# Second feed-forward, first chunk: token tiles stationary instead of weight columns, and a transposition of its hidden units

## Chip, cores and metric

The kernel runs on one core of a Trainium2 chip (trn2). The metric is the device time of one execution in microseconds (us); several executions are taken and their median is given. A profiled execution gives the rows quoted below; all times in rows count from the start of its span.

## What is computed

Two transformer blocks in float32 on 256 tokens of width 1024. The change touches only the feed-forward part of the second block:

```python
h2 = _rmsnorm(x, norm2_w) * (1.0 + scale2) + shift2
ffn = jnp.dot(jax.nn.silu(jnp.dot(h2, w_ffn_gate)) * jnp.dot(h2, w_ffn_up), w_ffn_down)
x = x + gate2 * ffn
```

with `w_ffn_gate` and `w_ffn_up` 1024 x 2816 and `w_ffn_down` 2816 x 1024. Before it stand the first block, the second block's attention and retention, and their output projection; after it one last norm.

## The kernel before

**Split products.** Every float32 operand of a large product is written as an upper part that TensorE multiplies in one pass (type fp32r) and the rest: weights as `w_hi` and `w_lo`, rows as `xT_hi` and `xT_lo` (or `sT_hi` and `sT_lo`). A product is the sum of three: hi by hi, hi by lo, lo by hi. ScalarE (ACT) makes the upper part of each weight unit, VectorE (DVE) the lower one.

**Units.** Weights come in units of 128 partitions x 2 contraction tiles x 512 columns, in `raw`. ACT copies a unit to `w_hi` when its load has landed and when the PE has finished with the unit four before it (`SPLIT = 4` slots; semaphore `units_used`); DVE then writes `w_lo` (semaphore `lo_done`). ACT and DVE each execute strictly in the order in which their code is written, so a wait in one instruction holds back all that stand behind it. `split_to(u)` splits all units up to u at that place of the code; in the loop of the feed-forward `ffn_split(q)` does it for one unit, two units ahead of the PE (`FFN_AHEAD = 2`).

**Chunks.** The 2816 hidden units are 11 chunks of 256. A chunk needs four gate-and-up units (kp 0 to 3, each 256 gate columns beside 256 up columns, over 2 of the 8 contraction tiles) and two units of `w_ffn_down`. The first chunk's four units are `U_FN` to `U_FN + 3`. From `U_FNL = U_FN + 4` on, the PE runs `two_chunks`, five times two halves of six units e: e 0 to 3 are the next chunk's gate and up, e 4 and 5 the down product of the chunk before, whose result is added up in banks 4 to 7 of PSUM.

**The first chunk** is written apart, because the second tile of 128 tokens is normed late. Weights are stationary (128 of the columns at a time) and tokens move: `unit_T2_first` multiplies by the first 128 tokens (upper and lower parts together, 256 columns moving, L1814), `unit_T2_second` by the second 128 (L1823) and adds the `w_lo` products over all 256 tokens (L1825). Banks 0 and 1 then hold the gate part with hidden units on partitions, banks 2 and 3 the up part, each with its minor products beside it in columns 256 to 511. Between kp 2 and kp 3 of the first tile stand 16 products that norm and transpose the second tile (`normed_rows`, L2131). ACT modulates the result, DVE splits it into `xT` (L1390, L1391) and signals each pair of contraction tiles with `affine_lo`.

**The hidden units.** ACT copies the minor products (`ffn_minor`, L967), DVE adds them (`ffn_hidden`, L1629, semaphore `ffn_sums`), ACT takes tanh (L972), DVE makes silu(gate) times up (L1632, L1634), ACT rounds it into `sT_hi` (`ffn_hi`, L958) and DVE takes the rest into `sT_lo` (`ffn_lo`, L1621). Hidden units are then already on partitions, as the down product needs them. For the first chunk all of this stands between `split_to(U_FN + 3 + FFN_AHEAD)`, which splits the second chunk's units e 0 and e 1, and the loop, whose first splits are e 2 and e 3 (L987 on ACT, L1643 on DVE). The second chunk's products go to the same banks 0 to 3 (`unit_T2`, L1777 and L1780) and wait for `ffn_sums` there.

Of the kernel before, what the change touches and what calls it, by code (L numbers as in the profile page):

```python
# [15 lines left out]
SEQ = 256  # L16
# [43 lines left out]
def constants():  # L60
# [79 lines left out]
    "ada_rows": "PE: the first norm's shift and scale summed over the partitions", "ada_rows_2": "PE: the second norm's", "ada_rows_out": "ACT: their copy", "ada_cols": "PE: as columns",  # L140
    "mod_1": "DVE: columns of the first norm", "mod_2": "DVE: columns of the second norm",

    "ffn_minor": "ACT: copies of the minor products of a chunk's gate and up part", "ffn_sums": "DVE: a chunk's gate (odd counts) and up part (even) out of their banks", "ffn_tanh": "ACT: tanh(gate / 2)", "ffn_silu": "DVE: twice silu", "ffn_hid": "DVE: twice the hidden units",     "ffn_hi": "ACT: upper halves", "ffn_lo": "DVE: lower halves", "ffn_out": "PE: the output's banks", "out_gated": "DVE: units of w_out times the gate's columns", "down_gated": "DVE: units of w_ffn_down times the gate's columns", "y_scaled": "ACT: parts of the output scaled",
    "out_weighted": "DVE: a part of the residual times final_norm_w_2",
}

# [25 lines left out]
def build(nc, x, p, g_mix, w_in, b_forget, swa_sinks, w_br_swa, w_br_fox, w_mix_out, g_mlp, w_ff1, w_ff2,  # L172
# [87 lines left out]
    with ExitStack() as ctx:  # L260
# [5 lines left out]
        def sem(name):  # L266
            return sems[name]
# [295 lines left out]
        def _(act):  # L563
# [408 lines left out]
                nc.scalar.activation(ffn_act[:, par, :], ffn_gate[:, par, :], ACT.Tanh, scale=0.5).then_inc(sem("ffn_tanh"), 1)  # L972

            split_to(U_FN + 3 + FFN_AHEAD)
            ffn_minor(0, FF_CHUNKS + 1, U_FN + 4)
            ffn_tanh(0, 1)
            ffn_hi(0, 1)
            def ffn_two_chunks(i, last):
                def ffn_split(q):
                    u = U_FNL + q  # L980
                    per = 64 if len(st.loads[u]) == 2 else 32
                    if q in (4, 5, 10, 11) or last and q in (12, 13):
                        act.wait_ge(sem("down_gated"), i * 4 + {4: 1, 5: 2, 10: 3, 11: 4, 12: 5, 13: 6}[q])
                    else:
                        act.wait_ge(landed[st.slot[u]], i * per + st.landed[u])
                    act.wait_ge(units_used, i * 12 + (u - SPLIT + 1))
                    nc.scalar.activation(w_hi[:, u % SPLIT, :, :], raw[:, st.slot[u], :, :], ACT.Copy).then_inc(hi_done, 1)  # L987

                for half in range(2):
                    for q in range(FFN_AHEAD, 4 + FFN_AHEAD):  # L990
                        ffn_split(6 * half + q)
                    ffn_minor(1 - half, i * 2 + (FF_CHUNKS + half + 2), i * 12 + (U_FNL + 6 * half + 4))
                    ffn_tanh(1 - half, i * 4 + (2 * half + 3))
                    for q in range(4 + FFN_AHEAD, 6 + FFN_AHEAD):
                        ffn_split(6 * half + q)
                    ffn_hi(1 - half, i * 2 + (half + 2))

            with act.Fori(0, FN_LAST) as i:
                ffn_two_chunks(i, False)
# [22 lines left out]
        def _(dve):  # L1022
# [601 lines left out]
            def ffn_hidden(par, count, minor):  # L1624

                for i, v in enumerate((ffn_gate, ffn_hid)):
                    v = v[:, par, :].rearrange("p (k n) -> p k n", k=2)
                    dve.wait_ge(sem("ffn_minor"), minor + i)
                    nc.vector.tensor_tensor(v, B[:, 2 * i:2 * i + 2, 0:SEQ], v, ALU.add).then_inc(sem("ffn_sums"), 1)  # L1629
                dve.wait_ge(sem("ffn_tanh"), count)  # L1630
                a = ffn_act[:, par, :]
                nc.vector.scalar_tensor_tensor(a, a, 1.0, ffn_gate[:, par, :], ALU.add, ALU.mult).then_inc(sem("ffn_silu"), 1)  # L1632
                dve.wait_ge(sem("ffn_silu"), count)
                nc.vector.tensor_tensor(ffn_hid[:, par, :], ffn_hid[:, par, :], a, ALU.mult).then_inc(sem("ffn_hid"), 1)  # L1634

            split_to(U_FN + 3 + FFN_AHEAD)
            ffn_hidden(0, 1, 1)
            ffn_lo(0, 1)
            def ffn_two_chunks(i, last):
                def ffn_split(q):  # L1640
                    u = U_FNL + q
                    dve.wait_ge(hi_done, i * 12 + (u + 1))
                    nc.vector.tensor_tensor(w_lo[:, u % SPLIT, :, :], raw[:, st.slot[u], :, :],  # L1643
                                            w_hi[:, u % SPLIT, :, :].bitcast(F32), ALU.subtract).then_inc(lo_done, 1)

                def gate_down(q):

                    u = U_FNL + q
                    dve.wait_ge(landed[st.slot[u]], i * (64 if len(st.loads[u]) == 2 else 32) + st.landed[u])
                    v = raw[:, st.slot[u], :, :]  # L1650
                    nc.vector.tensor_tensor(v, v, gate_b[:, 1, :].rearrange("p (h n) -> p h n", h=2), ALU.mult).then_inc(sem("down_gated"), 1)

                for half in range(2):
                    for q in range(FFN_AHEAD, 4 + FFN_AHEAD):
                        ffn_split(6 * half + q)
                        if q < 4:
                            gate_down(6 * half + q + 2)
                        elif last and half:
                            gate_down(6 * half + q + 2)
                    ffn_hidden(1 - half, i * 2 + (half + 2), i * 4 + (2 * half + 3))  # L1660
                    ffn_split(6 * half + 4 + FFN_AHEAD)
                    if last and half:
                        ffn_lo(1 - half, i * 2 + (half + 2))
                        ffn_split(6 * half + 5 + FFN_AHEAD)
                    else:
                        ffn_split(6 * half + 5 + FFN_AHEAD)
                        ffn_lo(1 - half, i * 2 + (half + 2))
# [43 lines left out]
        def _(pe):  # L1711
# [54 lines left out]
                        m.then_inc(sem("first_bank"), 1)  # L1766
                m.then_inc(units_used, 1)

            def unit_T2(u, x2, kt0, first, last, sums=None, free=None):

                s = u % SPLIT
                for i in range(4):
                    if free is not None and i % 2 == 0:
                        pe.wait_ge(sem(sums), free + i // 2)
                    cols = slice(i * P, (i + 1) * P)
                    for kk in range(2):
# [28 lines left out]
                            first and kk == 0, last and kk == 1)  # L1805
                return m

            def unit_T2_first(u, x2, kt0, first):

                s = u % SPLIT  # L1810
                for i in range(4):
                    cols = slice(i * P, (i + 1) * P)
                    for kk in range(2):
                        nc.tensor.matmul(B[:, i, :].rearrange("p (e n) -> p e n", e=2)[:, :, 0:P], w_hi[:, s, kk, cols],  # L1814
                                         x2[:, kt0 + kk, :, 0:P], start=first and kk == 0, stop=False)

            def unit_T2_second(u, x2, kt0, last, tiles=range(4)):

                s = u % SPLIT
                for i in tiles:  # L1820
                    cols = slice(i * P, (i + 1) * P)
                    for kk in range(2):
                        nc.tensor.matmul(B[:, i, :].rearrange("p (e n) -> p e n", e=2)[:, :, P:2 * P], w_hi[:, s, kk, cols],  # L1823
                                         x2[:, kt0 + kk, :, P:2 * P], start=False, stop=False)
                        m = nc.tensor.matmul(B[:, i, SEQ:2 * SEQ], w_lo[:, s, kk, cols], x2[:, kt0 + kk, 0, :], start=False,  # L1825
                                             stop=last and kk == 1)
                    if last and i == 1:
                        m.then_inc(sem("first_bank"), 1)
# [437 lines left out]
            for kp in range(4):  # L2266
# [84 lines left out]
```

## Time and profile before

| | us |
|---|---|
| median of 3 executions | 822.38 (822.33 to 822.6) |
| profiled execution | 822.93 |
| its span | 821.3 |
| PE busy in it | 811.9 (99%) |
| DVE busy | 629.0 (77%) |
| ACT busy | 463.1 (56%) |

PE's busy time counts overlapping, pipelined matmuls, so it is not a measure of its pace; the start of one matmul to the start of the next is. The profiled execution lies 0.55 us over the median, and 1.6 us of its time lie outside the span.

### The profile page before, as it was taken

The numbers are of one execution on the slowest core, as the hardware profiler recorded it, in microseconds if no ns is written. First come the engines' busy times: TensorE is split into PE (matmuls) and PEld (weight loads), VectorE is DVE, ScalarE is ACT, GpSimd is POOL, SyncE is SP. The second block draws the span as 40 slices with busy tenths as digits, with TensorE's granted clock in tenths as the row PEclk, the third lists the DMA queues.
The fourth block names the chain that finished last, engine by engine and source line by source line (L and its number), as shares of the span: only waits on it lengthen the run. The fifth ranks groups of instructions, "written<-read, shape, count | busy, mean of one in ns | idle before, by whom it ended". The sixth has DMA issues, their size and how long they took to land.

```text
span 821.3 us, 12286 instructions
## 1 busy us (share of the span) xinstructions
PE 811.9 (99%) x4272; PEld 678.1 (83%) x4272; DVE 629.0 (77%) x959; ACT 463.1 (56%) x745; POOL 61.9 (8%) x89
## 2 busy tenths in 40 slices
PE   9999999999999999999999999999999999999996
PEld 7897778898888888877978877888888888888885
DVE  5567777687888898878878996556796877677776
ACT  6658765466555555568544456446346654455444
POOL 2100000110011110301410000010000000000000
PEclk9999999999999999999999999999999999999998
DMA  9867435779999998643965564554554666655641
GB/s 295 280 191 244 142 120 184 256 271 406 338 344 335 322 333 327 191 121 105 260 226 142 166 219 137 171 154 154 180 156 126 201 190 208 199 175 172 208 132 52
DMA packets 89212, 173.15 MB, mean 211 GB/s; under 512 B 6552, under 2 KB 37000, under 8 KB 89040
## 3 DMA queue, kind: packets, MB, share of 16 engines
q1 hardware_dynamic: 83008, 142.56, 53.7%
q0 software_dynamic: 6000, 29.93, 10.5%
q8 instruction: 27, 0.44, 0.2%
q14 instruction: 17, 0.14, 0.1%
q10 hardware_dynamic: 160, 0.07, 0.0%
HBM read 170.42 MB, written 1.06 MB: 209 GB/s over the span
## 4 chain that ended last, share of the span: by engine, by line
PE 94%; DVE 2%; issue 1%; DMA 1%; ACT 1%; SPq 0%; POOLq 0%; POOL 0%; ACTq 0%; DVEq 0%
PE B L1714 19%; PE B L1716 19%; PE B L1715 19%; PE B L1777 15%; PE B L1780 8%; PE B L1857 2%; PE B L1792 2%; PE B L1887 2%; PE B L1865 1%; PE B L1878 1%; PE B L2131 1%; PE B L1795 1%; DVE w_lo L1037 1%; DMA h<-in_x_dram 1%; PE B L1823 0%
## 5 line engine op out<-in xcount | busy, mean ns | idle before, releaser
L1037 DVE TENSOR_TENSOR w_lo<-raw,w_hi 128x1024 fp32r<-128x1024 f32 (+3 forms) x154 | 184.8, 1210 | 47.4 <-ACT w_hi L574 45.7
L1714 PE MATMUL B<-w_hi,xT 128*128 128x512 f32 (+3 forms) x536 | 209.4, 391 | 0.0
L574 ACT ACTIVATE w_hi<-raw 128x1024 fp32r<-128x1024 f32 (+3 forms) x154 | 157.4, 1029 | 88.1 <-PE B L1716 74.1
L1716 PE MATMUL B<-w_hi,xT 128*128 128x512 f32 (+3 forms) x536 | 204.5, 381 | 0.0
L1715 PE MATMUL B<-w_lo,xT 128*128 128x512 f32 (+3 forms) x536 | 204.1, 381 | 0.0
L1714 PEld LDWEIGHTS B<-w_hi,xT 128*128 128x128 f32 x536 | 100.7, 188 | 20.7 <-issue 2.2
L1716 PEld LDWEIGHTS B<-w_hi,xT 128*128 128x128 f32 x536 | 100.6, 188 | 19.7
L1715 PEld LDWEIGHTS B<-w_lo,xT 128*128 128x128 f32 x536 | 100.9, 188 | 17.4
L1777 PE MATMUL B<-xT,w_hi 128*128 128x512 f32 x320 | 100.5, 395 | 0.0
L987 ACT ACTIVATE w_hi<-raw 128x1024 fp32r<-128x1024 f32 x60 | 62.2, 1055 | 42.5 <-PE B L1780 30.9
L1307 DVE TENSOR_TENSOR w_lo<-raw,w_hi 128x1024 fp32r<-128x1024 f32 x56 | 67.2, 1221 | 21.7 <-ACT w_hi L792 20.8
L1714 PE MATMUL B<-w_hi,sT 128*128 128x512 f32 (+1 forms) x201 | 78.9, 393 | 0.0
L1643 DVE TENSOR_TENSOR w_lo<-raw,w_hi 128x1024 fp32r<-128x1024 f32 x60 | 72.5, 1220 | 7.6 <-ACT w_hi L987 7.6
L1715 PE MATMUL B<-w_lo,sT 128*128 128x512 f32 (+1 forms) x201 | 77.9, 387 | 0.0
L1716 PE MATMUL B<-w_hi,sT 128*128 128x512 f32 (+1 forms) x201 | 77.9, 387 | 0.0
L792 ACT ACTIVATE w_hi<-raw 128x1024 fp32r<-128x1024 f32 x56 | 57.6, 1055 | 34.7 <-PE B L1780 30.2
L1780 PEld LDWEIGHTS B<-xT,w_lo 128*128 128x128 f32 x320 | 60.1, 188 | 14.1
L1777 PE MATMUL B<-sT,w_hi 128*128 128x512 f32 x224 | 70.3, 395 | 0.0
L1780 PE MATMUL B<-xT,w_lo 128*128 128x256 f32 x320 | 62.9, 278 | 0.0
L1315 DVE SCALAR_TENSOR_TENSOR Z<-Z,small 128x1536 f32<-128x1536 f32 x28 | 50.8, 1813 | 0.0
L1780 PEld LDWEIGHTS B<-sT,w_lo 128*128 128x128 f32 x224 | 42.1, 188 | 9.9
L1777 PEld LDWEIGHTS B<-xT,w_hi 128*128 128x128 f32 x320 | 49.4, 189 | 0.9 <-DVE Z L1629 0.2
(273 smaller groups left out, 1070.1 us busy)
## 6 DMA issues: line engine op xcount, KB each, us to landing
raw<-in_w_in_dram SPq DMA_DIRECT2D x79, 512.0 KB, 3.8
raw<-in_w_ff_dram SPq DMA_DIRECT2D x64, 512.0 KB, 7.4
Z<-in_w_ada_dram POOLq DMA_DIRECT2D x32, 768.0 KB, 7.5
raw<-in_w_ffn_gate_dram SPq DMA_DIRECT2D x44, 256.0 KB, 3.3
raw<-in_w_ffn_up_dram SPq DMA_DIRECT2D x44, 256.0 KB, 3.9
raw<-in_w_ffn_down_dram SPq DMA_DIRECT2D x20, 512.0 KB, 4.4
raw<-in_w_mix_out_dram SPq DMA_DIRECT2D x8, 512.0 KB, 3.8
raw<-in_w_ple_gate_dram SPq DMA_DIRECT2D x8, 512.0 KB, 4.5
```

The costliest lines, as they stand in the source:

```text
L574: nc.scalar.activation(w_hi[:, u % SPLIT, :, 0:n], raw[:, st.slot[u], :, 0:n], ACT.Copy).then_inc(hi_done, 1)
L792: nc.scalar.activation(w_hi[:, u % SPLIT, :, :], raw[:, st.slot[u], :, :], ACT.Copy).then_inc(hi_done, 1)
L987: nc.scalar.activation(w_hi[:, u % SPLIT, :, :], raw[:, st.slot[u], :, :], ACT.Copy).then_inc(hi_done, 1)
L1037: nc.vector.tensor_tensor(w_lo[:, u % SPLIT, :, 0:n], raw[:, st.slot[u], :, 0:n], w_hi[:, u % SPLIT, :, 0:n].bitcast(F32), ALU.subtract).t ...
L1307: nc.vector.tensor_tensor(w_lo[:, u % SPLIT, :, :], raw[:, st.slot[u], :, :], w_hi[:, u % SPLIT, :, :].bitcast(F32), ALU.subtract).then_in ...
L1315: nc.vector.scalar_tensor_tensor(ada_acc[:, 1536 * q:1536 * (q + 1)], ada_raw[:, q, :], silu_now, ada_acc[:, 1536 * q:1536 * (q + 1)], ALU ...
L1643: nc.vector.tensor_tensor(w_lo[:, u % SPLIT, :, :], raw[:, st.slot[u], :, :], w_hi[:, u % SPLIT, :, :].bitcast(F32), ALU.subtract).then_in ...
L1714: nc.tensor.matmul(bank, xh, wh, start=start, stop=False)
L1715: nc.tensor.matmul(bank, xh, wl, start=False, stop=False)
L1716: return nc.tensor.matmul(bank, xl, wh, start=False, stop=stop)
L1777: nc.tensor.matmul(B[:, i, :], w_hi[:, s, kk, cols], x2[:, kt0 + kk, :, :].rearrange("p e n -> p (e n)"), start=first and kk == 0, stop=False)
L1780: m = nc.tensor.matmul(B[:, i, SEQ:2 * SEQ], w_lo[:, s, kk, cols], x2[:, kt0 + kk, 0, :], start=False, stop=last and kk == 1)
```

## The change

The first chunk's products are turned round: 128 tokens are stationary and a unit's 512 columns (256 gate, 256 up) move. `rows_by_upper` multiplies a tile of tokens, upper and lower part, by `w_hi`; `rows_by_lower` multiplies the upper part by `w_lo`. Bank t (0 and 1) then holds tokens of tile t on partitions, gate in columns 0 to 255 and up in 256 to 511, with all three products already added. No minor products are copied. ACT and DVE work per tile of tokens straight from the bank: tanh, silu, times up, with semaphore `first_evac` per tile. The second chunk's e 0 takes its banks in the order 2, 3, 0, 1. After e 1 the PE transposes the first chunk's hidden units into bank 4 (`first_T`, four transposes of 128 x 128), and only from there do ACT and DVE make `sT_hi` and `sT_lo`. Counts of `ffn_sums`, `ffn_minor`, `ffn_tanh`, `ffn_silu`, `ffn_hid` and `first_bank` are adapted to the missing first round. No DMA is changed. The diff, without those counts and the list of semaphore names:

```diff
@@ -972,9 +972,14 @@
     nc.scalar.activation(ffn_act[:, par, :], ffn_gate[:, par, :], ACT.Tanh, scale=0.5).then_inc(sem("ffn_tanh"), 1)
 
 split_to(U_FN + 3 + FFN_AHEAD)
-ffn_minor(0, FF_CHUNKS + 1, U_FN + 4)
-ffn_tanh(0, 1)
-ffn_hi(0, 1)
+for t in range(TILES):
+    if t == 0:
+        act.wait_ge(sem("first_rows"), 1)
+    else:
+        act.wait_ge(units_used, U_FN + 4)
+    nc.scalar.activation(ffn_act[:, 0, SEQ * t:SEQ * (t + 1)], B[:, t, 0:SEQ], ACT.Tanh, scale=0.5).then_inc(sem("ffn_tanh"), 1)
+act.wait_ge(sem("first_T"), 1)
+nc.scalar.activation(sT_hi[:, 0:2, :], B[:, 4, :].rearrange("p (k n) -> p k n", k=2), ACT.Copy).then_inc(sem("ffn_hi"), 1)
 def ffn_two_chunks(i, last):
     def ffn_split(q):
         u = U_FNL + q
...
@@ -1627,15 +1632,22 @@
         v = v[:, par, :].rearrange("p (k n) -> p k n", k=2)
         dve.wait_ge(sem("ffn_minor"), minor + i)
         nc.vector.tensor_tensor(v, B[:, 2 * i:2 * i + 2, 0:SEQ], v, ALU.add).then_inc(sem("ffn_sums"), 1)
-    dve.wait_ge(sem("ffn_tanh"), count)
+    dve.wait_ge(sem("ffn_tanh"), count + 1)
     a = ffn_act[:, par, :]
     nc.vector.scalar_tensor_tensor(a, a, 1.0, ffn_gate[:, par, :], ALU.add, ALU.mult).then_inc(sem("ffn_silu"), 1)
-    dve.wait_ge(sem("ffn_silu"), count)
+    dve.wait_ge(sem("ffn_silu"), count + 1)
     nc.vector.tensor_tensor(ffn_hid[:, par, :], ffn_hid[:, par, :], a, ALU.mult).then_inc(sem("ffn_hid"), 1)
 
 split_to(U_FN + 3 + FFN_AHEAD)
-ffn_hidden(0, 1, 1)
-ffn_lo(0, 1)
+for t in range(TILES):
+    a = ffn_act[:, 0, SEQ * t:SEQ * (t + 1)]
+    dve.wait_ge(sem("ffn_tanh"), t + 1)
+    nc.vector.scalar_tensor_tensor(a, a, 1.0, B[:, t, 0:SEQ], ALU.add, ALU.mult).then_inc(sem("ffn_silu"), 1)
+    dve.wait_ge(sem("ffn_silu"), t + 1)
+    nc.vector.tensor_tensor(ffn_hid[:, 0, SEQ * t:SEQ * (t + 1)], B[:, t, SEQ:2 * SEQ], a, ALU.mult).then_inc(sem("first_evac"), 1)
+dve.wait_ge(sem("ffn_hi"), 1)
+nc.vector.tensor_tensor(sT_lo[:, 0:2, :], B[:, 4, :].rearrange("p (k n) -> p k n", k=2), sT_hi[:, 0:2, :].bitcast(F32),
+                        ALU.subtract).then_inc(sem("ffn_lo"), 1)
 def ffn_two_chunks(i, last):
     def ffn_split(q):
         u = U_FNL + q
...
@@ -1766,11 +1778,14 @@
             m.then_inc(sem("first_bank"), 1)
     m.then_inc(units_used, 1)
 
-def unit_T2(u, x2, kt0, first, last, sums=None, free=None):
+def unit_T2(u, x2, kt0, first, last, sums=None, free=None, order=range(4)):
 
     s = u % SPLIT
-    for i in range(4):
-        if free is not None and i % 2 == 0:
+    for i in order:
+        if sums == "first_evac":
+            if i < 2:
+                pe.wait_ge(sem(sums), i + 1)
+        elif free is not None and i % 2 == 0:
             pe.wait_ge(sem(sums), free + i // 2)
         cols = slice(i * P, (i + 1) * P)
         for kk in range(2):
...
@@ -1805,29 +1820,19 @@
                 first and kk == 0, last and kk == 1)
     return m
 
-def unit_T2_first(u, x2, kt0, first):
+def rows_by_upper(u, kt0, t, first):
 
     s = u % SPLIT
-    for i in range(4):
-        cols = slice(i * P, (i + 1) * P)
-        for kk in range(2):
-            nc.tensor.matmul(B[:, i, :].rearrange("p (e n) -> p e n", e=2)[:, :, 0:P], w_hi[:, s, kk, cols],
-                             x2[:, kt0 + kk, :, 0:P], start=first and kk == 0, stop=False)
-
-def unit_T2_second(u, x2, kt0, last, tiles=range(4)):
+    for kk in range(2):
+        for i, rows in enumerate((xT_hi, xT_lo)):
+            nc.tensor.matmul(B[:, t, :], rows[:, kt0 + kk, rows_of(t)], w_hi[:, s, kk, :], start=first and kk == 0 and i == 0, stop=False)
+
+def rows_by_lower(u, kt0, t, last):
 
     s = u % SPLIT
-    for i in tiles:
-        cols = slice(i * P, (i + 1) * P)
-        for kk in range(2):
-            nc.tensor.matmul(B[:, i, :].rearrange("p (e n) -> p e n", e=2)[:, :, P:2 * P], w_hi[:, s, kk, cols],
-                             x2[:, kt0 + kk, :, P:2 * P], start=False, stop=False)
-            m = nc.tensor.matmul(B[:, i, SEQ:2 * SEQ], w_lo[:, s, kk, cols], x2[:, kt0 + kk, 0, :], start=False,
-                                 stop=last and kk == 1)
-        if last and i == 1:
-            m.then_inc(sem("first_bank"), 1)
-    if 3 in tiles:
-        m.then_inc(units_used, 1)
+    for kk in range(2):
+        m = nc.tensor.matmul(B[:, t, :], xT_hi[:, kt0 + kk, rows_of(t)], w_lo[:, s, kk, :], start=False, stop=last and kk == 1)
+    return m
 
 def last_unit(u, xh, xl, kt0, banks):
 
...
@@ -2270,16 +2275,23 @@
         normed_rows(h, 1, (5, 7))
     pe.wait_ge(sem("affine_lo"), 8 + kp + 1)
     pe.wait_ge(hi_done, U_FN + kp + 1)
-    unit_T2_first(U_FN + kp, xT, 2 * kp, kp == 0)
+    rows_by_upper(U_FN + kp, 2 * kp, 0, kp == 0)
 for kp in range(2):
     pe.wait_ge(sem("affine_lo"), 12 + kp + 1)
+    rows_by_upper(U_FN + kp, 2 * kp, 1, kp == 0)
     pe.wait_ge(lo_done, U_FN + kp + 1)
-    unit_T2_second(U_FN + kp, xT, 2 * kp, False)
-for tiles in ((0, 1), (2, 3)):
-    for kp in (2, 3):
-        pe.wait_ge(sem("affine_lo"), 12 + kp + 1)
-        pe.wait_ge(lo_done, U_FN + kp + 1)
-        unit_T2_second(U_FN + kp, xT, 2 * kp, kp == 3, tiles)
+    for t in range(TILES):
+        m = rows_by_lower(U_FN + kp, 2 * kp, t, False)
+    m.then_inc(units_used, 1)
+for kp in (2, 3):
+    pe.wait_ge(lo_done, U_FN + kp + 1)
+    m = rows_by_lower(U_FN + kp, 2 * kp, 0, kp == 3)
+m.then_inc(sem("first_rows"), 1)
+for kp in (2, 3):
+    pe.wait_ge(sem("affine_lo"), 12 + kp + 1)
+    rows_by_upper(U_FN + kp, 2 * kp, 1, False)
+    m = rows_by_lower(U_FN + kp, 2 * kp, 1, kp == 3)
+    m.then_inc(units_used, 1)
 def two_chunks(i, opens, last=False):
 
     for half in range(2):
...
@@ -2288,9 +2300,14 @@
             if e == 4:
                 pe.wait_ge(sem("ffn_lo"), i * 2 + (half + 1))
             pe.wait_ge(lo_done, i * 12 + (u + 1))
-            if e < 4:
-                unit_T2(u, xT, 2 * e, e == 0, e == 3, "ffn_sums", i * 4 + (2 * half + 1) if e == 0 else None)
-            else:
+            if opens and half == 0 and e == 0:
+                unit_T2(u, xT, 0, True, False, "first_evac", None, (2, 3, 0, 1))
+            elif e < 4:
+                unit_T2(u, xT, 2 * e, e == 0, e == 3, "ffn_sums", i * 4 + (2 * half - 1) if e == 0 else None)
+            if opens and half == 0 and e == 1:
+                pe.wait_ge(sem("first_evac"), TILES)
+                transposes((4,), lambda t, k: ffn_hid[:, 0, t * SEQ + k * P:t * SEQ + (k + 1) * P], "first_T")
+            if e >= 4:
                 unit_wide(u, sT_hi, sT_lo, 2 * half + e - 4, acc, opens and half == 0 and e == 4, False,
                           7 if last and half and e == 5 else None)
 
```

On PE, the first chunk from the norm's products of the second tile on, before (the names are bank <- moving or stationary operands, and in brackets the semaphores waited for):

```order
2223 L2131 MATMUL B<-rstd_id,h 128x128 x7
2224 L1814 MATMUL B<-xT,w_hi 128x2x128 [waits hi_done,affine_lo]
2225 L1814 MATMUL B<-xT,w_hi 128x2x128 x7
2226 L1823 MATMUL B<-xT,w_hi 128x2x128 [waits lo_done,affine_lo]
2227 L1825 MATMUL B<-xT,w_lo 128x256
2228 L1823 MATMUL B<-xT,w_hi 128x2x128
```

and after:

```order
2223 L2136 MATMUL B<-rstd_id,h 128x128 x7
2224 L1828 MATMUL B<-w_hi,xT 128x512 [waits hi_done,affine_lo]
2225 L1828 MATMUL B<-w_hi,xT 128x512 x3
2226 L1828 MATMUL B<-w_hi,xT 128x512 [waits affine_lo]
2227 L1828 MATMUL B<-w_hi,xT 128x512 x3
2228 L1834 MATMUL B<-w_lo,xT 128x512 [waits lo_done]
2229 L1834 MATMUL B<-w_lo,xT 128x512 x3
```

Half as many matmuls, each with twice the columns; the waits for tokens and for split weights stand between them as before.

On PE, the end of the second chunk's e 1 and the start of its e 2, before:

```order
2306 L1780 MATMUL B<-xT,w_lo 128x256 x2
2307 L1777 MATMUL B<-xT,w_hi 128x512 x2
2308 L1780 MATMUL B<-xT,w_lo 128x256 x2
2309 L1777 MATMUL B<-xT,w_hi 128x512 [waits lo_done]
2310 L1777 MATMUL B<-xT,w_hi 128x512
```

and after:

```order
2262 L1792 MATMUL B<-xT,w_hi 128x512 x2
2263 L1795 MATMUL B<-xT,w_lo 128x256 x2
2264 L1862 MATMUL B<-cst,Z 128x128 [waits first_evac]
2265 L1862 MATMUL B<-cst,Z 128x128 x3
2266 L1792 MATMUL B<-xT,w_hi 128x512 [waits lo_done]
2267 L1792 MATMUL B<-xT,w_hi 128x512
```

The four transposes now stand between e 1 and e 2; e 2 waits for its `w_lo`, as before.

On ACT, from the splits of e 0 and e 1 (L574) to that of e 2, before:

```order
442 L574 ACTIVATE w_hi<-raw 128x1024 [waits units_used,landed4]
443 L574 ACTIVATE w_hi<-raw 128x1024 [waits units_used,landed5]
444 L967 ACTIVATE Z<-B 128x512 [waits first_bank]
445 L967 ACTIVATE Z<-B 128x512 [waits units_used]
446 L972 ACTIVATE Z<-Z 128x512 [waits ffn_sums]
447 L958 ACTIVATE sT<-Z 128x2x256 [waits ffn_hid]
448 L998 UNCONDITIONAL_BRANCH
449 L998 ISA
450 L986 ISA [waits landed0]
451 L987 ACTIVATE w_hi<-raw 128x1024 [waits units_used]
```

and after:

```order
442 L574 ACTIVATE w_hi<-raw 128x1024 [waits units_used,landed4]
443 L574 ACTIVATE w_hi<-raw 128x1024 [waits units_used,landed5]
444 L980 ACTIVATE Z<-B 128x256 [waits first_rows]
445 L980 ACTIVATE Z<-B 128x256 [waits units_used]
446 L982 ACTIVATE sT<-B 128x2x256 [waits first_T]
447 L1003 UNCONDITIONAL_BRANCH
448 L1003 ISA
449 L991 ISA [waits landed0]
450 L992 ACTIVATE w_hi<-raw 128x1024 [waits units_used]
```

The copy into `sT_hi` still stands directly ahead of e 2's `w_hi`, but it now waits for the transposes on PE (`first_T`) where it waited for DVE (`ffn_hid`).

## Rows read from the trace of the kernel before

**Rows 1.** Page: busy PE, and the chain that ended last, by engine.
```profile
PE 811.9 (99%) x4272; PEld 678.1 (83%) x4272; DVE 629.0 (77%) x959; ACT 463.1 (56%) x745; POOL 61.9 (8%) x89
PE 94%; DVE 2%; issue 1%; DMA 1%; ACT 1%; SPq 0%; POOLq 0%; POOL 0%; ACTq 0%; DVEq 0%
```

**Rows 2.** Timeline of PE, first chunk: start us, duration us, what, count.
```profile
628.12 3.07 PE L1814 MATMUL B<-xT,w_hi 128*128 128x256 f32 x24
631.32 2.02 PE L2131 MATMUL B<-rstd_id,h 128*128 128x128 f32 x16
633.10 1.21 PE L1814 MATMUL B<-xT,w_hi 128*128 128x256 f32 x8
634.14 0.38 PE L1823 MATMUL B<-xT,w_hi 128*128 128x256 f32 x1
...
641.92 0.63 PE L1777 MATMUL B<-xT,w_hi 128*128 128x512 f32 x2
```

**Rows 3.** Timeline of PE: 512-column products of a down unit, then the next chunk.
```profile
657.25 0.39 PE L1716 MATMUL B<-w_hi,sT 128*128 128x512 f32 x1
...
658.61 0.39 PE L1716 MATMUL B<-w_hi,sT 128*128 128x512 f32 x1
658.84 0.61 PE L1777 MATMUL B<-xT,w_hi 128*128 128x512 f32 x2
```

**Rows 4.** Timeline of DVE around the first chunk; brackets: idle before, and releaser.
```profile
630.89 0.29 DVE L1376 TENSOR_SCALAR rstd_id<-cst,small 128x128 f32<-128x128 f32 x1
633.65 0.43 DVE L1391 TENSOR_TENSOR xT<-Z,xT 128x256 fp32r<-128x256 f32 x1
...
638.30 2.36 DVE L1037 TENSOR_TENSOR w_lo<-raw,w_hi 128x1024 fp32r<-128x1024 f32 x2
```

**Rows 5.** Timeline of PE: second chunk's third group of e 0, e 1, e 2.
```profile
643.50 0.72 PE L1777 MATMUL B<-xT,w_hi 128*128 128x512 f32 x2
...
644.99 0.63 PE L1777 MATMUL B<-xT,w_hi 128*128 128x512 f32 x2
...
647.78 0.65 PE L1777 MATMUL B<-xT,w_hi 128*128 128x512 f32 x2
```

**Rows 6.** Timeline of ACT: the copy into sT_hi, the splits of e 2, e 3.
```profile
644.80 0.63 ACT L958 ACTIVATE sT<-Z 128x512 fp32r<-128x512 f32 x1 [1.56 <-DVE Z L1634]
645.34 1.99 ACT L987 ACTIVATE w_hi<-raw 128x1024 fp32r<-128x1024 f32 x2
```

**Rows 7.** Timeline of DVE: sT_lo, and w_lo of e 2.
```profile
645.46 0.69 DVE L1621 TENSOR_TENSOR sT<-Z,sT 128x512 fp32r<-128x512 f32 x1 [0.70 <-ACT sT L958]
646.41 1.23 DVE L1643 TENSOR_TENSOR w_lo<-raw,w_hi 128x1024 fp32r<-128x1024 f32 x1 [0.26 <-ACT w_hi L987]
```

**Rows 8.** Timelines of PE and ACT: two banks of four transposes, earlier.
```profile
600.05 1.03 PE L1857 MATMUL B<-cst,nat 128*128 128x128 f32 x8
600.84 0.47 PE L1714 MATMUL B<-w_hi,xT 128*128 128x512 f32 x1
...
600.69 1.09 ACT L592 ACTIVATE sT<-B 128x512 fp32r<-128x512 f32 x2 [4.76 <-PE B L1857]
```

**Rows 9.** Timeline of PE: last half of the loop begins; the last matmul.
```profile
791.53 0.62 PE L1777 MATMUL B<-xT,w_hi 128*128 128x512 f32 x2
...
813.51 0.28 PE L1716 MATMUL B<-w_hi,sT 128*128 128x256 f32 x1
```

**Rows 10.** Stages: length, PE busy (count), granted clock, DMA share, GB/s.
```profile
814.00:815.80 1.80, 0.00 (x0) 1.00 0.12 44
815.80:821.00 5.20, 0.00 (x0) 0.50 0.53 186
```

**Rows 11.** Timeline of PE: the program's first matmuls.
```profile
1.44 2.93 PE L1895 MATMUL B<-ones_r 128*128 128x512 f32 x6 [1.44 <-DVE ones_r L1135]
4.30 0.27 PE L1901 MATMUL B<-cst,vrows 8*128 8x8 f32 x1
...
7.15 0.63 PE L1951 MATMUL B<-w_hi,xT 128*128 128x512 f32 x2
```

More of the change, by code:

```diff
@@ L141 @@
     "mod_1": "DVE: columns of the first norm", "mod_2": "DVE: columns of the second norm",
-    "ffn_minor": "ACT: copies of the minor products of a chunk's gate and up part", "ffn_sums": "DVE: a chunk's gate (odd counts) and up part (even) out of their banks", "ffn_tanh": "ACT: tanh(gate / 2)", "ffn_silu": "DVE: twice silu", "ffn_hid": "DVE: twice the hidden units",     "ffn_hi": "ACT: upper halves", "ffn_lo": "DVE: lower halves", "ffn_out": "PE: the output's banks", "out_gated": "DVE: units of w_out times the gate's columns", "down_gated": "DVE: units of w_ffn_down times the gate's columns", "y_scaled": "ACT: parts of the output scaled",
+    "first_rows": "PE: tiles of rows of the second feed-forward's first chunk", "first_evac": "DVE: their hidden units, the bank is free", "first_T": "PE: that chunk transposed", "ffn_minor": "ACT: copies of the minor products of a chunk's gate and up part", "ffn_sums": "DVE: a chunk's gate (odd counts) and up part (even) out of their banks", "ffn_tanh": "ACT: tanh(gate / 2)", "ffn_silu": "DVE: twice silu", "ffn_hid": "DVE: twice the hidden units",     "ffn_hi": "ACT: upper halves", "ffn_lo": "DVE: lower halves", "ffn_out": "PE: the output's banks", "out_gated": "DVE: units of w_out times the gate's columns", "down_gated": "DVE: units of w_ffn_down times the gate's columns", "y_scaled": "ACT: parts of the output scaled",
     "out_weighted": "DVE: a part of the residual times final_norm_w_2",
@@ L991, in ffn_two_chunks @@
                         ffn_split(6 * half + q)
-                    ffn_minor(1 - half, i * 2 + (FF_CHUNKS + half + 2), i * 12 + (U_FNL + 6 * half + 4))
-                    ffn_tanh(1 - half, i * 4 + (2 * half + 3))
+                    ffn_minor(1 - half, i * 2 + (FF_CHUNKS + half + 1), i * 12 + (U_FNL + 6 * half + 4))
+                    ffn_tanh(1 - half, i * 4 + (2 * half + 1))
                     for q in range(4 + FFN_AHEAD, 6 + FFN_AHEAD):
                         ffn_split(6 * half + q)
-                    ffn_hi(1 - half, i * 2 + (half + 2))
+                    ffn_hi(1 - half, i * 2 + (half + 1))
             with act.Fori(0, FN_LAST) as i:
@@ L1659, in ffn_two_chunks @@
                             gate_down(6 * half + q + 2)
-                    ffn_hidden(1 - half, i * 2 + (half + 2), i * 4 + (2 * half + 3))
+                    ffn_hidden(1 - half, i * 2 + (half + 2), i * 4 + (2 * half + 1))
                     ffn_split(6 * half + 4 + FFN_AHEAD)
```

## The prediction, made before the changed kernel ran

> **What bounds the kernel now.** First the page: PE is busy 99% of the span and carries 94% of the chain that ended last [rows 1]. So a change counts here by what it adds to or takes from the sequence of matmuls, and by nothing else unless PE is made to wait. Next the timeline of PE in the first chunk: from 634.14 to 641.92 it starts a matmul every 0.12 us without a gap [rows 2]. Then the same timeline in the loop: a chunk's half takes 16.59 us, and from the half that begins at 658.84 [rows 3] to the one at 791.53 [rows 9] there are eight, 132.69 / 8 = 16.59, so nothing ever waits there, down to the last matmul at 813.51. A delay of PE in the second chunk therefore reaches the end whole, and so does a gain. Last the timelines of ACT and DVE: e 2's splits begin directly behind the making of `sT_hi`. ACT starts the copy at 644.80 and `w_hi` at 645.34 [rows 6], DVE starts `w_lo` at 646.41 for 1.23, to 647.64 [rows 7], and PE starts e 2 at 647.78 [rows 5], the moment that e 1 ends. That chain is just in time today, with 0.1 us to spare, and it is the place to watch.
>
> **The products.** The order of PE shows 96 matmuls of 256 columns before and 48 of 512 after. The pace of the first: 64 of them fill 641.92 - 634.14 = 7.78, 0.1216 each [rows 2]. The pace of the second is that of L1714 to L1716, which have the same operands (a tile of rows stationary, 512 weight columns moving): six starts from 657.25 to 658.61, 0.227 each [rows 3]. Of the 32 early ones, the first 24 become 12: 12 x 0.227 = 2.72 instead of about 2.9. That gain is lost: PE then waits for the norm's diagonal `rstd_id`, which DVE finishes at 630.89 + 0.29 = 631.18, and the norm's products start at 631.32 as before [rows 2, 4]. The last 8 become 4: 633.10 + 0.91 = 634.01, and the next products need the second tile's first pair of tokens, which DVE finishes at 633.65 + 0.43 = 634.08 [rows 4]; they start at 634.14 as before. From there 64 become 32: 32 x 0.227 = 7.25 instead of 7.78, a gain of **0.53**; e 0 starts at 641.39. Within it the waits for tokens and for `w_lo` are met earlier than PE asks: `w_lo` of U_FN + 3 stands ahead of the pair of DVE rows that begin at 638.30 [rows 4], and PE first asks for it at 634.14 + 18 x 0.227 = 638.2.
>
> The Trainium skill ("TensorE: Matmul & The Clock Gate", section "Back-to-back issue gap") gives the gap of isolated matmuls as columns / 2.4 + 2.5 ns, so 109 and 216 ns; by that the 64 and the 32 cost 6.99 and 6.90 and the turn gains only 0.1. The rows above show 122 and 227 ns for these shapes with a weight load for each, and the sum goes by them.
>
> **The hidden units.** Before, e 0 waits once for DVE's sums of the up part: e 0 takes 644.99 - 641.92 = 3.07 and e 1 takes 647.78 - 644.99 = 2.79 with the same matmuls [rows 2, 5], so the wait and the restart cost 0.28. After, e 0 begins with the free banks 2 and 3 and comes to bank 0 at 641.39 + 1.40 = 642.8 and to bank 1 at 643.5. Bank 1 is ready 0.4 after its last matmul starts at 641.16, plus a tanh and two DVE operations on 256 columns; with the 0.55 and 0.69 that 512 columns take [rows 7, 8] that is 643.5 at the latest, and with half the columns earlier. DVE is free of its splits at 638.30 + 2.36 = 640.66 [rows 4]. So the **0.28** go; if I am wrong here, some 0.1 of them stay. The transposes are new on PE: eight take 600.84 - 600.05 = 0.79 [rows 8], so four take **0.40**, and up to 0.1 more for the restart.
>
> **The wait that is added.** e 1 ends at 641.39 + 2 x 2.79 = 646.97. There the transposes start, and PE could start e 2 at 647.4. But e 2 needs its `w_lo`. On ACT its `w_hi` is queued behind the copy into `sT_hi`, and that copy now waits for the transposes. In the rows of before ACT starts such a copy 600.69 - 600.05 = 0.64 after the first of a bank's four transposes starts [rows 8], so here at 646.97 + 0.64 = 647.61. From the copy on, the chain is the one of before, instruction by instruction: copy, `w_hi`, `w_lo`, PE, which took 644.80 to 647.64 and 0.06 of signalling, 2.90 [rows 5 to 7]. The copy now reads PSUM; those of L592 do too, two in 1.09 [rows 8], against 0.54 from the copy to `w_hi` in rows 6, so the price is the same. e 2 starts at 647.61 + 2.90 = **650.51**, after PE has stood for 3.1 us. ACT is idle from its second tanh (642.3) to 647.6 and DVE from about 643 to 648, both held by the same wait, with e 2's raw weights landed. Before, e 2 started at 647.78: the path is 2.73 longer, and with 0.09 for the restart after a gap **2.8**. As a sum: - 0.53 - 0.28 + 0.40 + 3.14 + 0.09 = + 2.82.
>
> Nothing gives that back. Behind e 2, DVE has to split e 3, e 4 and e 5 and gate the down weights, in the order of before and 2.8 later, and PE is 2.8 later too, so they stand to each other as before. The loads are issued as slots come free, later by as much as their use; no DMA and no queue of SP or POOL is touched. The eight halves run without a gap, and there is no slack at their end.
>
> **The clock.** One cost has no row of its own: what TensorE's clock does in a gap of 3.1 us. Inside the program PE has no gap over 0.3, and the granted clock is full. At the end PE starts its last matmul at 813.51, and the granted clock is 1.00 up to 815.8 and 0.50, the level of 1.2 GHz, behind it [rows 9, 10]: it fell about 2.0 us after the last matmul had gone through. The new gap is longer than that, and the four transposes ahead of it fill the array but half. So a fall is likelier than none. Its price lies between 0 and what the start of the program shows. There six 512-column matmuls take 4.30 - 1.44 = 2.86, 0.477 each, where 0.227 is the pace at the full clock, and by 7.15 pairs of them take the usual 0.47 [rows 3, 11]: at most 5.7 us at the low level, each of which loses half, so 2.9 at most. Here the array was busy until just before and is kept full behind the gap, so I take the middle, **1.5**.
>
> The Trainium skill (same page, section "Why this matters for your kernels") warns that an idle gap between bursts of matmuls returns the array to half rate; by its section "What's actually happening" the chip's watch on activity does not start with the kernel, so executions of the same kernel may differ here. The trace shows only the one fall at the end.
>
> **The cases.**
> - Stall, and the clock falls in it: 822.93 + 2.8 + 1.5 in the terms of the profiled execution; it lies 0.55 over the median, so **826.7** as a median. Chance 0.55. For it: the fall after 2.0 us at the end.
> - Stall, and the clock holds: 822.38 + 2.8 = **825.2**. Chance 0.33. For it: the gap is bounded by full activity on both sides, the end of the program is not.
> - Stall, and the clock stays low as long as at the start: 822.38 + 2.8 + 2.9 = 828.1. Chance 0.06. Against it: the start is broken by waits for loads and has small matmuls in it.
> - Not slower: e 2's `w_hi` doesn't wait for the transposes, and the chain runs in the idle time of ACT from 642.3. Then e 2 starts at 646.97 + 0.40 + 0.08 = 647.45 instead of 647.78, and the time is 822.38 - 0.33 = **822.05**. It decides once ACT starts `w_hi` by 645.1, 2.3 ahead of 647.45 as in rows 6 and 7. Against it stands the order on ACT, where the copy is ahead. Chance 0.04, for a misreading of that order.
> - The change does not do what it says (rows of 512 columns slower than 0.227 because the moving side reads weights split a moment ago): 32 x 0.02 = 0.6 more on either case of a stall. Chance 0.02.
>
> Forecast: 826.7. The range goes down to the case in which the clock holds, less 0.5 for a shorter chain, 824.7, and up to 827.8, most of the way to the long low clock. About 0.2% (1.6 us) is what a measurement of this kernel can tell from no change: slower by more than that 0.94, within it 0.04, faster 0.02.
>
> **What would show it.** In the profile after: e 0 starts 0.5 earlier and has no gap in it; on ACT the copy into `sT_hi` (L982) is idle 5 us before it, released by PE's transposes; DVE's `sT_lo` (L1649) likewise; PE is idle 3.1 us ahead of the first matmul of e 2, released by DVE's `w_lo`; the granted clock in a stage around 650 is under 1.00 if the fall came, and the 512-column matmuls then start 0.43 to 0.48 apart for some 3 us; halves of 16.59 us behind it. I am wrong if e 2 starts before 648, if PE waits elsewhere in the first chunk (for `first_evac` or for tokens) by over 0.3, or if the loop makes up for the delay.

## The result and the profile after

The changed kernel takes 826.86 us, the median of six executions (825.34 to 828.26), beside 822.62 (822.33 to 824.53) for the kernel before: a ratio of 1.005, 95% interval [1.004, 1.006]. It is slower by 4.2 us, 0.5%. The profiled execution is one of 826.83; four of the six lie between 826.67 and 826.94, one at 825.34 and one at 828.26.

| | before | after |
|---|---|---|
| profiled execution, us | 822.93 | 826.83 |
| its span | 821.3 | 825.2 |
| PE busy | 811.9 | 812.8 |
| PE instructions | 4272 | 4228 |
| mean granted clock | 0.997 | 0.996 |

The changed kernel's first chunk starts 0.60 earlier (627.52 instead of 628.12). That has nothing to do with the change: a matmul group at the start of the program, one long before any changed line, is earlier by the same 0.60 (10.09 instead of 10.69), as the program's first loads come in a little differently from execution to execution. So every comparison below counts from the start of the first chunk.

Timeline of PE in the changed kernel, first chunk and e 0 to e 2 (columns as in rows 2: start us, duration us, what, count; in brackets the idle time before and its releaser):

```profile
627.52 3.05 PE L1828 MATMUL B<-w_hi,xT 128*128 128x512 f32 x12
630.71 2.02 PE L2136 MATMUL B<-rstd_id,h 128*128 128x128 f32 x16
632.49 2.23 PE L1828 MATMUL B<-w_hi,xT 128*128 128x512 f32 x8
634.56 1.08 PE L1834 MATMUL B<-w_lo,xT 128*128 128x512 f32 x4
...
640.92 0.62 PE L1792 MATMUL B<-xT,w_hi 128*128 128x512 f32 x2
...
643.70 0.62 PE L1792 MATMUL B<-xT,w_hi 128*128 128x512 f32 x2
...
646.49 0.60 PE L1862 MATMUL B<-cst,Z 128*128 128x128 f32 x4
649.98 0.74 PE L1792 MATMUL B<-xT,w_hi 128*128 128x512 f32 x2 [2.89 <-DVE w_lo L1655]
650.56 0.40 PE L1795 MATMUL B<-xT,w_lo 128*128 128x256 f32 x2
650.80 0.92 PE L1792 MATMUL B<-xT,w_hi 128*128 128x512 f32 x2
651.51 0.63 PE L1795 MATMUL B<-xT,w_lo 128*128 128x256 f32 x2
651.94 1.05 PE L1792 MATMUL B<-xT,w_hi 128*128 128x512 f32 x2
...
654.45 0.64 PE L1792 MATMUL B<-xT,w_hi 128*128 128x512 f32 x2
...
657.25 0.40 PE L1726 MATMUL B<-w_hi,sT 128*128 128x512 f32 x1
```

Against rows 2 and 5: e 0 takes 643.70 - 640.92 = 2.78 and no longer 3.07, its wait is gone. e 1 ends at 646.49 and the four transposes follow at once. Then PE is idle for 2.89 us, released by DVE's `w_lo` of e 2; rows 5 have no idle time there. In e 2 the groups of four matmuls first start 0.82 apart (649.98, 650.80) and then 1.14 (651.94), where e 3, and e 1 and e 2 of before, keep 0.70: from 651 to 654 the array works slower. The view of stages of the changed kernel shows why (length, busy time of PE, PEld, DVE, ACT and POOL with counts, granted clock, DMA share, GB/s):

```profile
646.90:649.90 3.00, 0.19 (x2) 0.00 (x0) 1.90 (x3) 2.49 (x3) 0.00 (x0) 1.00 0.00 0
650.00:651.00 1.00, 1.00 (x5) 0.89 (x6) 1.00 (x2) 0.00 (x0) 0.00 (x0) 0.98 0.00 0
651.00:654.00 3.00, 3.00 (x10) 2.50 (x9) 3.00 (x4) 1.62 (x2) 0.00 (x0) 0.50 0.73 197
...
654.50:655.50 1.00, 1.00 (x7) 0.86 (x7) 0.97 (x1) 0.00 (x0) 0.00 (x0) 1.00 0.83 288
700.00:760.00 60.00, 60.00 (x321) 51.48 (x321) 43.46 (x47) 29.46 (x37) 0.00 (x0) 1.00 0.62 190
```

The granted clock is 0.50, the level of 1.2 GHz, in the three microseconds from 651, about 1 us after PE has gone back to work, and full again from 654.5 on. It was still 1.00 in the idle stretch itself (646.90 to 649.90). So the fall came behind the idle stretch and hit dense matmuls.

The wait itself is seen on the timeline of ACT:

```profile
647.12 0.60 ACT L982 ACTIVATE sT<-B 128x512 fp32r<-128x512 f32 x1 [5.62 <-PE B L1862]
647.62 1.99 ACT L992 ACTIVATE w_hi<-raw 128x1024 fp32r<-128x1024 f32 x2
```

and on that of DVE:

```profile
647.75 0.69 DVE L1649 TENSOR_TENSOR sT<-B,sT 128x512 fp32r<-128x512 f32 x1 [5.34 <-ACT sT L982]
648.70 1.23 DVE L1655 TENSOR_TENSOR w_lo<-raw,w_hi 128x1024 fp32r<-128x1024 f32 x1 [0.25 <-ACT w_hi L992]
```

These are rows 6 and 7 again, link by link, 2.3 us later on the clock: copy, `w_hi`, `w_lo`. New are the brackets: ACT idle 5.62 ahead of the copy, released by the transposes, DVE idle 5.34 behind it.

### The profile page after: what moved, and what is told of

It reads as the page before. It is cut to its first block, busy times and chain, and to the rows that moved or that the text cites. A ratio compares the mean times of both kernels' runs of the same rounds, so it can differ in the third digit from the quotient of the medians.

```text
span 825.2 us, 12187 instructions
## 1 busy us (share of the span) xinstructions
PE 812.8 (99%) x4228; PEld 676.7 (82%) x4228; DVE 627.8 (76%) x959; ACT 461.9 (56%) x744; POOL 61.9 (8%) x89
## 4 chain that ended last, share of the span: by engine, by line
PE 94%; DVE 3%; issue 2%; ACT 1%; ACTq 0%; POOLq 0%; POOL 0%; DVEq 0%
PE B L1726 19%; PE B L1728 18%; PE B L1727 18%; PE B L1792 15%; PE B L1795 8%; PE B L1862 2%; PE B L1807 2%; PE B L1892 2%; PE B L1870 1%; PE B L1883 1%; PE B L1810 1%; DVE w_lo L1042 1%; PE B L2136 1%; PE B L1828 1%; PE B L1776 0%
## 5 line engine op out<-in xcount | busy, mean ns | idle before, releaser
L574 ACT ACTIVATE w_hi<-raw 128x1024 fp32r<-128x1024 f32 (+3 forms) x154 | 157.4, 1030 | 87.9 <-PE B L1728 74.3
```

The source lines that it names most:

```text
L574: nc.scalar.activation(w_hi[:, u % SPLIT, :, 0:n], raw[:, st.slot[u], :, 0:n], ACT.Copy).then_inc(hi_done, 1)
```

## The experiments

Seven kernels, each against executions of the kernel before on the same chip.

**Splits first.** ACT and DVE split e 2 and e 3 before they turn to the transposes; the first round of their loop is written out for that. On ACT:

```diff
-            act.wait_ge(sem("first_T"), 1)
-            nc.scalar.activation(sT_hi[:, 0:2, :], B[:, 4, :]..., ACT.Copy).then_inc(sem("ffn_hi"), 1)
-            def ffn_two_chunks(i, last):
+            def ffn_two_chunks(i, last, opens=False):
...
                     for q in range(FFN_AHEAD, 4 + FFN_AHEAD):
+                        if opens and half == 0 and q == FFN_AHEAD + 2:
+                            act.wait_ge(sem("first_T"), 1)
+                            nc.scalar.activation(sT_hi[:, 0:2, :], B[:, 4, :]..., ACT.Copy).then_inc(sem("ffn_hi"), 1)
                         ffn_split(6 * half + q)
...
-            with act.Fori(0, FN_LAST) as i:
+            ffn_two_chunks(0, False, True)
+            with act.Fori(1, FN_LAST) as i:
```

and the same on DVE with `ffn_hi` and `sT_lo`.

> The changed kernel, but ACT makes the upper halves and DVE the lower halves (and gates) of the second chunk's units e 2 and e 3 before they turn to the transposed hidden units. Theory (the whole loss is the wait that was added on the path copy, w_hi, w_lo, PE): PE goes from the transposes straight into e 2, no idle time, granted clock 1.00 throughout; against the kernel before the path is 0.3 us shorter (0.53 + 0.28 gained, 0.48 paid for the transposes), so about 822.2 to 822.4 beside 822.6 of before, and all executions within 0.5 of each other. Rival (the turned products or the transposes cost time themselves): the time stays over 824.

Measured: 822.20 (822.04 to 822.73, 11 executions) beside 822.43 (822.21 to 822.83), ratio 0.9998 [0.9989, 1.0007]. The whole loss is gone; the 0.2 between the medians is as forecast, but cannot be told from nothing. Its timeline of PE:

```profile
646.48 0.60 PE L1866 MATMUL B<-cst,Z 128*128 128x128 f32 x4
646.83 0.71 PE L1796 MATMUL B<-xT,w_hi 128*128 128x512 f32 x2
```

of ACT:

```profile
641.39 2.00 ACT L990 ACTIVATE w_hi<-raw 128x1024 fp32r<-128x1024 f32 x2
647.12 0.60 ACT L996 ACTIVATE sT<-B 128x512 fp32r<-128x512 f32 x1 [3.73 <-PE B L1866]
```

and of DVE:

```profile
642.48 1.23 DVE L1654 TENSOR_TENSOR w_lo<-raw,w_hi 128x1024 fp32r<-128x1024 f32 x1
```

The transposes and the copy stand where they stood in the changed kernel (646.49 and 647.12). But `w_hi` of e 2 is begun at 641.39, in time that ACT otherwise spent waiting, and PE goes from the transposes into e 2 without a gap. The granted clock stays full (columns as in the view of stages above):

```profile
640.00:660.00 20.00, 20.00 (x109) 17.22 (x108) 16.65 (x21) 10.92 (x14) 0.00 (x0) 1.00 0.62 200
```

The turned products and the transposes cost nothing on balance; the place of the copy in the queue cost all of it. The four transposes take 0.35 of PE.

**The kernel before, with the wait alone.**

```diff
+            act.wait_ge(units_used, U_FN + 6)
             ffn_hi(0, 1)
             def ffn_two_chunks(i, last):
```

> The kernel before with one wait more: ACT's copy of the first chunk's hidden units into sT_hi waits until PE has ended the second chunk's e 1. No product is turned and nothing is transposed. Theory (the wait alone makes the loss): the copy starts 3.1 us later (647.9 instead of 644.8), e 2 with it, so 825.7 where the clock holds and 827.3 where it falls, beside 822.6. Rival (the turned products matter): within 1 us of the kernel before.

Measured: 827.26 (827.14 to 827.28, five executions), ratio 1.0057 [1.0043, 1.0070]. Nothing is turned here and nothing transposed, and the loss is as large as in the changed kernel and somewhat larger, 4.8 instead of 4.2. The trace shows the difference at e 2, which starts 650.44 - 627.72 = 22.72 after the first chunk (before 19.66, so 3.06 later), where the changed kernel, which has the gains of the turned products, is 2.80 later. Timeline of PE at e 2:

```profile
650.44 0.74 PE L1778 MATMUL B<-xT,w_hi 128*128 128x512 f32 x2 [2.92 <-DVE w_lo L1644]
```

and the stage behind it (columns as above):

```profile
650.00:656.00 6.00, 5.56 (x22) 4.74 (x23) 5.93 (x6) 2.19 (x3) 0.00 (x0) 0.72 0.58 175
```

The same idle time, and a mean granted clock of 0.72 in the six microseconds behind it: the clock fell here too, and by the times and the mean granted clocks (0.995 or 0.996) in all five executions. No transposes stand ahead of this gap, so the fall doesn't need them.

**The gap filled with 12 products.** To part the wait from the clock, PE is given work in the gap; the wait is left as it is.

```diff
                             transposes((4,), lambda t, k: ffn_hid[:, 0, ...], "first_T")
+                            for _ in range(12):
+                                nc.tensor.matmul(B[:, 6, :], ones_r[:, :], ones_r[:, None, :].to_broadcast([P, 4, P]), start=True, stop=True)
```

> The changed kernel with 12 additional products of ones (512 columns each, into bank 6, which is free; their result is not used) behind the transposes, so that PE works through 2.7 of the 3.1 us in which it would wait. The wait itself is unchanged: e 2 still starts 2.8 us later than before. Theory (of the 4.2 us lost, 2.8 are the wait and 1.6 the clock that fell in it): the clock doesn't fall, every execution takes 825.0 to 825.5, and 826.7 to 826.9 doesn't occur. Rival (the second part of the loss is not the idle array but the restart, loads or PSUM traffic): the time stays at 826.8 or rises.

Measured: 825.37 (825.27 to 825.77, five executions), ratio 1.0036 [1.0022, 1.0049]. Timeline of PE:

```profile
646.99 2.98 PE L2311 MATMUL B<-ones_r 128*128 128x512 f32 x12
650.13 0.73 PE L1792 MATMUL B<-xT,w_hi 128*128 128x512 f32 x2 [0.16 <-DVE w_lo L1655]
```

and the stage behind it:

```profile
650.00:656.00 6.00, 5.87 (x33) 5.16 (x34) 5.92 (x7) 2.68 (x3) 0.00 (x0) 1.00 0.59 180
```

e 2 starts as late as in the changed kernel (650.13 - 627.64 = 22.49 after the first chunk, there 22.46), but the clock stays at 1.00, and with 12 more matmuls than the changed kernel this one is 1.5 us faster. What this kernel takes over the kernel before, 2.9 us, is the wait less the small net gain of the change; against the kernel with the splits first the wait alone costs 825.37 - 822.20 = 3.2. The 1.5 above it is the price of the clock.

**The gap filled with 6 and with 3 products** (`range(6)`, `range(3)` in the same place).

> As the one before with 6 products of ones, so that the array is idle for about 1.7 us of the 3.1. Theory: the wait costs the same 2.8; whether the clock falls after 1.7 us of idleness is open, the trace of the kernel before has a fall 2.0 us after the last matmul and none after 0.3. If it holds 825.0 to 825.5, if it falls 826.7 to 826.9, and a mix is possible.

> The changed kernel with 3 products of ones behind the transposes: the array idle for about 2.2 us of the unchanged wait. Between 1.5 us, where five executions of five held the clock, and 2.9, where it fell in most. Expected if the fall goes by the length of idleness: a mix of 825.3 and 826.9, or one of the two in all.

Measured: with 6, 825.30 (825.24 to 825.80), ratio 1.0036 [1.0022, 1.0050]. With 3, 825.73 (825.48 to 826.95), ratio 1.0037 [1.0023, 1.0052]: 825.48, 825.66, 825.73, 826.65 and 826.95. The one profiled is that of 826.95. With 6 products, the timeline of PE at e 2:

```profile
650.00 0.74 PE L1792 MATMUL B<-xT,w_hi 128*128 128x512 f32 x2 [1.52 <-DVE w_lo L1655]
```

and the stage behind it:

```profile
650.00:656.00 6.00, 6.00 (x34) 5.25 (x35) 5.93 (x6) 2.81 (x4) 0.00 (x0) 1.00 0.63 180
```

With 3 products, the timeline of PE at e 2:

```profile
650.14 0.90 PE L1792 MATMUL B<-xT,w_hi 128*128 128x512 f32 x2 [2.19 <-DVE w_lo L1655]
```

and the stage behind it:

```profile
650.00:656.00 6.00, 5.86 (x25) 5.07 (x26) 5.85 (x6) 2.12 (x2) 0.00 (x0) 0.72 0.61 183
```

The first holds the clock, the second doesn't. In the second the clock is still full when PE starts e 2 at 650.14, and falls 0.4 us later:

```profile
650.00:650.50 0.50, 0.36 (x2) 0.32 (x3) 0.50 (x2) 0.00 (x0) 0.00 (x0) 1.00 0.00 0
650.50:651.00 0.50, 0.50 (x3) 0.40 (x2) 0.50 (x1) 0.00 (x0) 0.00 (x0) 0.53 0.00 0
```

With PE idle for 2.2 us the same kernel takes one of two times.

**ACT's part alone.** `w_hi` of e 2 and e 3 ahead of the copy, as in the first experiment, DVE as in the changed kernel.

> The changed kernel with only ACT's part of the reordering: w_hi of e 2 and e 3 ahead of the copy into sT_hi, while DVE still makes sT_lo first and w_lo of e 2 behind it. Theory (the loss is the chain behind the transposes, link by link): of the chain, the 0.54 of one ACT pass less the 0.2 that DVE's sT_lo then takes instead goes, e 2 starts 0.35 earlier than in the changed kernel with 2.5 us of idle PE: 825.0 where the clock holds, 826.6 where it falls. Rival (ACT alone holds PE): no idle PE and 822.2.

Measured: 826.40 (825.11 to 826.47, five executions), ratio 1.0041 [1.0027, 1.0055]. Two are at 825.11 and 825.43, three at 826.40 to 826.47, near the 825.0 and 826.6 that were expected for a clock that holds or falls, and nowhere between them. The profiled execution is the one of 825.11. Timeline of ACT:

```profile
641.64 2.00 ACT L990 ACTIVATE w_hi<-raw 128x1024 fp32r<-128x1024 f32 x2
```

of DVE:

```profile
648.00 0.69 DVE L1651 TENSOR_TENSOR sT<-B,sT 128x512 fp32r<-128x512 f32 x1 [5.34 <-ACT sT L996]
648.61 1.21 DVE L1657 TENSOR_TENSOR w_lo<-raw,w_hi 128x1024 fp32r<-128x1024 f32 x1
```

of PE:

```profile
649.87 0.73 PE L1794 MATMUL B<-xT,w_hi 128*128 128x512 f32 x2 [2.54 <-DVE w_lo L1657]
```

and the stage behind it:

```profile
650.00:656.00 6.00, 6.00 (x34) 5.23 (x35) 6.00 (x6) 2.96 (x4) 0.00 (x0) 1.00 0.66 188
```

`w_hi` has long been made, and still DVE holds PE for 2.54 instead of 2.89: both queues have the same fault, and mending one gives back 0.35 of idle time (e 2 starts 649.87 - 627.77 = 22.10 after the first chunk instead of 22.46).

**Splits first, and the wait for the norm used.** The changed kernel's PE waits for the second tile's `rstd_id`, as the forecast worked out. Two products that need nothing of it are moved ahead of it:

```diff
                 if kp == 3:
+                    pe.wait_ge(lo_done, U_FN + 1)
+                    rows_by_lower(U_FN, 0, 0, False)
                     pe.wait_ge(sem("h_done"), 16)
...
-                for t in range(TILES):
+                for t in range(TILES) if kp else (1,):
                     m = rows_by_lower(U_FN + kp, 2 * kp, t, False)
```

> The kernel with the splits first, and two of the turned products (upper rows of the first token tile by the first unit's w_lo, 2 x 0.227) moved from behind the second tile's norm to ahead of it, where PE waits about 0.45 us for the diagonal rstd_id. Theory (that wait swallowed the 0.35 us that the turned products gain ahead of the norm, and nothing else is late within 0.4 us of it): the norm's products start as before, all behind them 0.45 earlier, 821.75, and 0.7 to 0.8 under the kernel before. Rival (another wait stands right behind it, for the second tile's tokens or the last unit's w_lo): no change, 822.2.

Measured: 821.92 (821.54 to 822.49, 11 executions) beside 822.53 (822.12 to 824.06, 14 executions), ratio 0.9991 [0.9982, 1.0000]. The timeline of PE:

```profile
628.16 3.05 PE L1832 MATMUL B<-w_hi,xT 128*128 128x512 f32 x12
631.05 0.62 PE L1838 MATMUL B<-w_lo,xT 128*128 128x512 f32 x2
631.50 1.95 PE L2140 MATMUL B<-rstd_id,h 128*128 128x128 f32 x16
...
647.14 0.71 PE L1796 MATMUL B<-xT,w_hi 128*128 128x512 f32 x2
```

From the first chunk's start to e 2 it is 647.14 - 628.16 = 18.98, where the kernel with the splits first takes 646.83 - 627.52 = 19.31. The norm's products start 3.34 after the chunk instead of 3.19, so PE now arrives 0.15 too late for them, where the expectation had them start as before: 0.33 of the 0.45 are left. The medians agree with it, 0.6 under the kernel before, but the interval reaches to no change. It is the fastest kernel here, and not by an amount that these runs prove.

## Why the prediction was right

The forecast was 826.7 with the stall and the clock's fall; it is 826.86. By its steps, counted from the first chunk's start:

- **The gain ahead of the norm is lost.** Right. The norm's products start at 630.71 - 627.52 = 3.19 after the chunk, before at 631.32 - 628.12 = 3.20 [rows 2].
- **The turned products, -0.53.** From 634.14 to 641.92 [rows 2], with the shift of 0.60 from 633.54, they should have taken 7.25; e 0 starts at 640.92, 7.38. The gain is 0.40. What was a little off is the pace of before. PE pauses for the second tile's tokens in both kernels, and such a pause costs a restart of about 0.1, as at the third group of e 0 [rows 5]. The 7.78 of before contain it (the second of the 64 products starts 634.36 - 634.14 = 0.22 behind the first, the others 0.12 apart), and the forecast spread it over the pace of 0.1216; the 32 x 0.227 of after were booked without it. From the timeline of PE before:

```profile
634.36 0.28 PE L1825 MATMUL B<-xT,w_lo 128*128 128x256 f32 x1
634.48 0.28 PE L1823 MATMUL B<-xT,w_hi 128*128 128x256 f32 x1
```

- **e 0's wait, -0.28.** Right: 2.78 instead of 3.07.
- **The transposes, +0.40.** 646.83 - 646.48 = 0.35 in the kernel with the splits first, which has no gap behind them, and about 0.1 for the restart.
- **The chain behind them.** From the first transpose to the copy 647.12 - 646.49 = 0.63 (0.64 taken from rows 8), from the copy to e 2 649.98 - 647.12 = 2.86 (2.90 taken). e 2 starts 649.98 - 627.52 = 22.46 after the chunk, before 19.66: 2.80 later, where 2.73 stood in the forecast. That this is the cause and not a companion is shown by two experiments from both sides: take the copy's place in the queue away and the loss is gone (822.20), put the wait alone into the kernel before and it is there (827.26).
- **The clock, +1.5.** The size was right, the picture of the fall in part luck. The forecast had the clock fall within the gap, because the trace of before shows it down 2.0 us after the last matmul. It stayed full through the 2.89 idle microseconds and fell 1.0 us after the restart. Nor is 2.0 us the rule at the end of the program: in the kernel with the splits first the last matmul ends at 812.91, and the clock is still full 5.1 us behind it (timeline of PE, then the view of stages):

```profile
812.63 0.28 PE L1732 MATMUL B<-w_hi,sT 128*128 128x256 f32 x1
...
812.90:818.00 5.10, 0.01 (x1) 0.00 (x0) 2.46 (x8) 2.83 (x8) 0.54 (x1) 1.00 0.50 178
```

The half-filled array of the transposes, the forecast's other argument, is not needed for a fall either: the kernel before with the wait has none there. As to the size, e 2 lasts 654.45 - 649.98 = 4.47 instead of 2.79, so 1.68, of which 0.09 are the restart that was booked before: 1.6. The middle between the bounds was an estimate that happened to be near, and the upper bound rests on the pace of the first six matmuls alone, since the profile of before gives the granted clock of that stretch as 1.00. The experiment with 12 products measures the price apart, 826.86 - 825.37 = 1.5.

- **Nothing gives it back.** Right: 2.80 + 1.68 - 0.60 = 3.88 between the two profiled executions at e 3's start, 795.41 - 791.53 = 3.88 at the last half of the loop [rows 9], and 3.90 at their ends. Without the shift of 0.60 that is 2.80 + 1.68 = 4.48, where 4.3 stood in the forecast; most of the difference is the 0.1 of the turned products and the 0.1 of the clock. The loop neither won nor lost.
- **The chances.** The case in which the clock holds is the execution of 825.34 (by its time and its mean granted clock of 0.997, which is 0.994 to 0.996 in the five others; it was not profiled), where 825.2 was given. So both main cases occur in one kernel, and which of them a median shows depends on how often the clock falls.

What stays open is the execution of 828.26, 1.4 over its neighbours; it has no profile. Its mean granted clock is 0.994, the lowest of all executions here, which points to a longer low stretch, the forecast's third case (828.1). The kernel before has single ones that are late too (824.53, 824.06), but that of 824.06 has a mean clock of 0.998 like its neighbours, so they do not explain it.

## What to carry to other kernels

When a result starts to pass through one more engine, look at what is queued behind the instruction that now waits for it, on every engine that touches it: here a copy of half a microsecond held the next weights' split, and with it the bound engine. Moving the urgent work ahead of the new wait, on all queues concerned, repaired it; on one queue it gave back only 0.35. And count a gap of some microseconds in dense matmuls half as dear again if it is long enough for the clock to fall: filling it with useless matmuls was worth 1.5 us here.

## What the runs showed of the hardware

Behind a gap of 2 to 3 us TensorE's clock falls in some executions and holds in others. By the times, PE idle for 1.5 us: none of five; 2.2 us: two of five; 2.5 us: three of five; 2.9 us: ten of eleven (five of six of the changed kernel, five of five of the kernel before with the wait). The mean granted clocks part them in the same way, 0.997 or more where it held and 0.996 or less where it fell. That a gap of 2.9 us is worse than one of 1.5 us is clear from these counts; the order in between is not, with five executions each.

The forecast had taken one chance for the whole kernel; it is one for each execution. A fall cost PE 1.6 us in each of the three traces that have one (e 2 takes 4.45 to 4.47 instead of 2.79 and 0.09 for the restart), and 1.1 to 1.5 us by the times. In none of the three did it lie in the gap: the array had been back at work for 1.0, 0.9 and 0.4 us (2.9, 2.9 and 2.2 us idle) when it was throttled. The Trainium skill ("TensorE: Matmul & The Clock Gate", section "What's actually happening") says that the chip watches activity on a rhythm that does not begin with the kernel, which fits times that differ between executions of one kernel; the rows shown here do not show that rhythm itself.
